# An expert mixer's weighted sum kept in one PSUM bank with its feature halves on two partition halves, and own rows and norm weights read by DMA

## The edit

The sum takes one bank: features 0 to 511 on partitions 0 to 63, features 512 to 1023 on partitions 64 to 127, each with a diagonal of 64 columns in place of 128. The freed bank joins the ring of PSUM banks. The own rows of x (each twice, 0.5 MB) and the norm's weights, broadcast to all partitions (0.5 MB), come by DMA into the last slot of the ring of rows (`XROW`, `GR`), in place of matmuls that transposed x and spread the weights. h is summed in two banks of the ring (`own_rows`), read there by ScalarE and VectorE, and summed a second time into the expert's bank (`kept_t`). The transposed h takes x through an identity matmul in `add_t`, in place of a GpSimd product that VectorE added. After the experts both halves of h are copied, then transposed four at a time, and the sum of squares of the two halves is joined by a matmul with `dup`.

```diff
...
 FOUND = TOPK // 2
-RING, DIAGS, H_ROW, VALUE_ROW = 6, 4, 3, 4
+RING, DIAGS, GAIN_ROW, VALUE_ROW = 6, 4, 5, 4
 PARTED = 2
-PSUM_RING = 6
+PSUM_RING = 7
+
+BY_BANK = (0, 1, 4, 5, 2, 3, 6, 7)
 WARM = 4
...
-    diag = [at(f"diag{j}", [P, P], c + 10 * KB + j * KB // 2) for j in range(DIAGS)]
+    diag = [at(f"diag{j}", [P, CHUNK], c + 10 * KB + j * KB // 4) for j in range(DIAGS)]
...
                     sp.wait_ge(s_x2l, 4)
                 elif n == BY_MIXED[1]:
                     sp.wait_ge(s_x2l, 4)
-                    sp.wait_ge(s_xi_moved, 1)
+                    sp.wait_ge(s_kept, 1)
                     sp.wait_ge(*ps.is_full(("q_t", 0, 1)))
                 elif n == BY_PARTS:
                     sp.wait_ge(*ps.is_full("og1"))
...
             sp.dma_start(keys_t[:].rearrange("p u n -> p (u n)"), ins["keys_t"]).then_inc(s_keys, 16)
             for n in (*range(U_OUT, U_WQ), BY_VALUES[0], BY_PARTS):
                 unit(n)
-            sp.dma_start(XI_IN[:].rearrange("p d t -> p (d t)"), ins["x_own_t"]).then_inc(s_xi, 16)
-            for n in (U_WQ + 1, BY_SPARE[0], U_WQ + 4, U_WQ + 5, LAST, *BY_KEYS, U_WQ + 6, U_WQ + 7, *BY_MIXED):
+            sp.dma_start(XI[:].rearrange("p d t -> p (d t)"), ins["x_own_t"]).then_inc(s_xi, 16)
+            for n in (U_WQ + 1, BY_SPARE[0], U_WQ + 4, U_WQ + 5, LAST):
+                unit(n)
+            sp.wait_ge(*ps.is_full("pv"))
+            for half in range(2):
+                sp.dma_start(XROW[half * CHUNK:(half + 1) * CHUNK, :], ins["x"][OWN:SEQ, :]).then_inc(s_rows, 16)
+            sp.dma_start(GR[:], ins["gain_ffn"].broadcast_to([P, D])).then_inc(s_rows, 16)
+            for n in (*BY_KEYS, U_WQ + 6, U_WQ + 7, *BY_MIXED):
                 unit(n)
             for half in range(2):
                 mine = slice(half * ND // 2, (half + 1) * ND // 2)
...
-            pool.wait_ge(s_xi, 16)
-            pool.wait_ge(*ps.is_full("wo2"))
-            nc.gpsimd.tensor_copy(XI[:], XI_IN[:]).then_inc(s_xi_moved, 1)
 ...
-                if j == H_ROW:
-                    pool.wait_ge(s_h0_used, 1)
+                if j == GAIN_ROW:
+                    pool.wait_ge(s_kept, 1)
-                        pool.wait_ge(*ps.was_read(f"gain{g}"))
+                        pool.wait_ge(*ps.was_read(f"h{g}"))
...
             def add_t(k):
-                fold_t(f"wo{k}_t", 5 + k).then_inc(*ps.made(f"wo{k}_t"))
+
+                pe.wait_ge(*ps.was_read(f"wo{k}"))
+                pe.wait_ge(*ps.is_free(f"wo{k}_t"))
+                o = ps.at(f"wo{k}_t")
+                mm(o[:, 0:P], ident[:], XI[:, 2 * k:2 * k + 2, :].rearrange("p d t -> p (d t)"), start=True, stop=False)
+                for i in range(2):
+                    last = mm(o[:, i * CHUNK:(i + 1) * CHUNK], R[buffer(5 + k)][:, i * P:(i + 1) * P], dup[:, 0:CHUNK],
+                              start=False, stop=(i == 1))
+                last.then_inc(*ps.made(f"wo{k}_t"))
+
+            def kept_t():
+
+                pe.wait_ge(*ps.all_read(PSUM_RING))
+                for g in range(2):
+                    mm(acc[g * CHUNK:(g + 1) * CHUNK, :], dup[:, 0:CHUNK], R2[g][:], start=True, stop=False)
+                for g in range(2):
+                    last = mm(acc[g * CHUNK:(g + 1) * CHUNK, :], ident[:, 0:CHUNK], XROW[:, g * SEQ:(g + 1) * SEQ], start=False,
+                              stop=False)
+                last.then_inc(s_kept, 1)
+
+            def own_rows(g):
+
+                pe.wait_ge(*ps.is_free(f"h{g}"))
+                for k in (2 * g, 2 * g + 1):
+                    pe.wait_ge(*ps.was_read(f"wo{k}"))
+                mm(ps.at(f"h{g}")[:], dup[:], R2[g][:], start=True, stop=False).then_inc(s_hmade, 1)
+                pe.wait_ge(s_rows, 48)
+                mm(ps.at(f"h{g}")[:], ident[:], XROW[:, g * SEQ:(g + 1) * SEQ], start=False, stop=True).then_inc(*ps.made(f"h{g}"))
             pe.wait_ge(s_m2, 1)
             halves("wo0", U_OUT, M2, 0, GLA_HEADS)
             halves("wo1", U_OUT + 1, M2, 0, GLA_HEADS)
             halves("wo2", U_OUT + 2, M2, 0, GLA_HEADS // 2)
+            pe.wait_ge(s_xi, 16)
             pe.wait_ge(s_m2, 2)
             pe.wait_ge(*ps.was_read("pv"))
             halves("wo0", U_OUT, M2, GLA_HEADS)
...
             halves("wo3", U_OUT + 3, M2, 0, ND // 2)
             add_t(2)
             halves("wo3", U_OUT + 3, M2, ND // 2)
+            own_rows(0)
             pe.wait_ge(s_x2l, 2)
             halves(("wq", 0, 0), U_WQ, X2, 0, ND // 2)
             add_t(3)
...
             key_scores(0)
-            pe.wait_ge(s_xi_moved, 1)
-            for g in range(2):
-                pe.wait_ge(*ps.all_read(PSUM_RING + g))
-                for half in range(2):
-                    for d in range(4):
-                        last = mm(acc[g][half * CHUNK:(half + 1) * CHUNK, d * P:(d + 1) * P], XI[:, 4 * g + d, :], ident[:],
-                                  start=(d == 0), stop=False)
-            for g in range(2):
-                for k in (2 * g, 2 * g + 1):
-                    pe.wait_ge(*ps.was_read(f"wo{k}"))
-                mm(acc[g][:], dup[:], R2[g][:], start=False, stop=True).then_inc(s_hmade, 1)
-
-            for g in range(2):
-                name = f"gain{g}"
-                pe.wait_ge(*ps.is_free(name))
-                for d in range(4):
-                    c = G_FFN + 4 * g + d
-                    last = mm(ps.at(name)[:, d * P:(d + 1) * P], gain_t[:, c:c + 1].broadcast_to([P, P]), ident[:],
-                              start=True, stop=True)
-                last.then_inc(*ps.made(name))
-
+            own_rows(1)
+            kept_t()
             for side in range(2):
                 query(1, 0, side)
-            for g in range(2):
-                pe.wait_ge(s_h0, g + 1)
-                last = mm(acc[g][:], ident[:], H0[:, g * SEQ:(g + 1) * SEQ], start=True, stop=False)
-            last.then_inc(s_h0_used, 1)
             pe.wait_ge(s_emb, 16 * KE)
             pe.wait_ge(s_pt_in, 16)
             embed()
...
                     pe.wait_ge(s_row[j % RING], 16 * (j // RING + 1))
                     pe.wait_ge(s_diag, j + 1)
                     for half in range(2):
-                        last = mm(acc[half][:], diag[j % DIAGS][:], row[j % RING][:, D + half * SEQ:D + (half + 1) * SEQ],
-                                  start=False, stop=(j == PAIRS - 1))
-                        if half or j == PAIRS - 1:
-                            last.then_inc(s_val, 1)
+                        last = mm(acc[half * CHUNK:(half + 1) * CHUNK, :], diag[j % DIAGS][:],
+                                  row[j % RING][:, D + half * SEQ:D + (half + 1) * SEQ], start=False, stop=(j == PAIRS - 1))
+                    last.then_inc(s_val, 1)
                     if r + 1 < ROUNDS:
                         if r and i < 4:
...
                             key_scores(r + 1)
-            for g in range(2):
-                pe.wait_ge(s_acc_d if g else s_acc_a, 1)
-                for d in range(4):
-                    last = nc.tensor.transpose(acc[g][:, d * CHUNK:(d + 1) * CHUNK],
-                                               H[0:CHUNK, (4 * g + d) * P:(4 * g + d + 1) * P], ident[0:CHUNK, 0:CHUNK])
+            pe.wait_ge(s_acc_a, 1)
+            pe.wait_ge(s_acc_d, 1)
+            pe.wait_ge(*ps.is_free("h_t1"))
+            for b in range(2):
+                for c in range(2):
+                    last = nc.tensor.transpose(h_t[b][:, c * P:(c + 1) * P], H[:, (2 * b + c) * P:(2 * b + c + 1) * P], ident[:])
                 last.then_inc(s_ht, 1)
             def squares(k):
...
                 fold_t(f"g{k}_t", 11 + k).then_inc(*ps.made(f"g{k}_t"))
             pe.wait_ge(s_x2l, 5)
-            halves("g0", U_GATE, X2, 0, ND // 2)
+            halves("g0", U_GATE, X2, 0, ND // 2, order=BY_BANK)
             pe.wait_ge(s_x2l, 6)
-            halves("g0", U_GATE, X2, ND // 2)
+            halves("g0", U_GATE, X2, ND // 2, order=BY_BANK)
+            pe.wait_ge(s_ssq, NT + 4)
+            pe.wait_ge(*ps.is_free("own_ssq"))
+            mm(ps.at("own_ssq")[:, 0:1], dup[:], ssq_half[:, 0:1], start=True, stop=True).then_inc(*ps.made("own_ssq"))
             halves("g1", U_GATE + 1, X2)
             halves("g2", U_GATE + 2, X2)
             halves("g3", U_GATE + 3, X2, 0, 2)
...
             for half in range(2):
                 query_t(0, half)
             for g in range(2):
-                act.wait_ge(s_hmade, g + 1)
-                A(H0[:, g * SEQ:(g + 1) * SEQ], acc[g][:], ACT.Copy).then_inc(s_h0, 1)
-            act.wait_ge(s_h0, 2)
-            own_norm(NT, H0, XF[:])
+                act.wait_ge(*ps.is_full(f"h{g}"))
+                A(XF[:, g * SEQ:(g + 1) * SEQ], ps.at(f"h{g}")[:], ACT.Square, accum_out=ssq_half[:, g:g + 1]).then_inc(s_ssq, 1)
+            act.wait_ge(s_ssq, NT + 2)
+            A(rms[:, 0:2], ssq_half[:], ACT.Copy, accum_out=ssq[:, NT:NT + 1]).then_inc(s_ssq, 1)
+            act.wait_ge(s_ssq, NT + 3)
```

(100 more changed lines are left out.)

## What the kernel has to compute

```python
def rms_norm(x, g):
    xf = x.astype(jnp.float32)
    y = xf * lax.rsqrt(jnp.mean(xf * xf, axis=-1, keepdims=True) + RMS_EPS)
    return (y * g.astype(jnp.float32)).astype(x.dtype)
...
    def block(xb):                       # peer_ffn: 8 heads, 128 x 128 keys, 16 experts of each head
...
        gate = jax.nn.softmax(top, axis=-1)
        act = jnp.einsum('thkd,td->thk', u_tab[e], xb).astype(jnp.float32)
        hid = (gate * jax.nn.gelu(act, approximate=False)).astype(xb.dtype)
        return jnp.einsum('thk,thkd->td', hid, v_tab[e])
...
        h = h + jnp.concatenate([o_gla, o_att], axis=-1) @ w_out[i]
        h = h + peer_ffn(rms_norm(h, norm_ffn[i]), peer_wq[i], peer_subkeys[i], peer_u[i], peer_v[i])
        gate = jax.nn.sigmoid(rms_norm(h, norm_ple[i]) @ w_ple_gate[i])
        h = h + (p[i] @ w_ple[i]) * gate
    return rms_norm(h, final_norm)
```

## Baseline

| | before |
| --- | --- |
| time, median of 3 runs (lowest to highest) | 381.27 us (379.68 to 384.01) |
| profiled execution: its own time | 380.49 us |
| span of its slowest core (all cores) | 378.7 us (374.3 to 378.7) |
| mean granted TensorE clock of the cores | 0.951 to 0.967 |
| busy share: TensorE, VectorE, ScalarE, GpSimd | 82%, 67%, 34%, 28% |
| DMA | 104.50 MB, mean 276 GB/s |

### Its profile

The page is one execution under the profiler, slowest core; times in us unless marked ns, Lnnn a source line. Parts: engine busy times, 40 slices in busy tenths (PEclk is TensorE's granted clock), DMA queues, the critical chain, the costliest instruction groups (busy, mean ns, idle before and its releaser), DMA issues.

```text
span 378.7 us, 4564 instructions; the slowest of 8 cores (374.3 to 378.7 us)
## 1 busy us (share of the span) xinstructions
PE 308.7 (82%) x1568; PEld 213.8 (56%) x1568; DVE 252.7 (67%) x683; ACT 128.0 (34%) x243; POOL 105.8 (28%) x106
## 2 busy tenths in 40 slices
PE   4999998389999998997667797667996696665795
PEld 2788898379999998782222463222752232222284
DVE  0765188899755474945877557975778866886514
ACT  3674159352665352420030000314010304440063
POOL 3220008640000000334334324335332432434004
PEclk9999999869999999999989999999996989999998
DMA  7999515170899986899999999999999999999600
GB/s 172 321 352 323 221 51 215 41 293 0 278 332 319 345 311 211 292 288 332 347 339 343 347 344 341 345 314 317 337 337 347 344 334 348 344 343 286 257 0 28
DMA packets 17541, 104.50 MB, mean 276 GB/s; under 512 B 2416, under 2 KB 3568, under 8 KB 6384
## 3 DMA queue, kind: packets, MB, share of 16 engines
q0 software_dynamic: 9504, 67.11, 52.3%
q1 hardware_dynamic: 8016, 37.12, 29.1%
HBM read 103.96 MB, written 0.26 MB: 275 GB/s over the span
## 4 chain that ended last, share of the span: by engine, by line
PE 49%; DMA 23%; DVE 17%; ACT 5%; issue 3%; POOL 0%; DVEq 0%; SPq 0%; ACTq 0%; POOLq 0%
DMA expert_row<-uv,expert 19%; PE bank L613 9%; PE bank L827 9%; DVE expert_row L1434 6%; PE bank L779 4%; PE bank L573 4%; PE bank L575 4%; PE bank L574 4%; PE bank L585 3%; PE bank L586 3%; DMA expert_row<-uv,last_expert_parts 3%; DVE diag L1439 2%; DVE hit L1412 2%; DMA gains_t<-gains_t 2%; PE bank L596 1%
## 5 line engine op out<-in xcount | busy, mean ns | idle before, releaser
L827 PE MATMUL bank<-expert_row,diag 128*128 128x512 f32 x256 | 128.4, 633 | 50.0 <-DVE diag L1439 49.6
L827 PEld LDWEIGHTS bank<-expert_row,diag 128*128 128x128 f32 x256 | 45.9, 196 | 123.8 <-issue 122.3
L534 POOL DMA_INDIRECT expert_row<-uv,expert x62 | 69.8, 1126 | 128.9 <-PE bank L827 107.9
L1434 DVE SCALAR_TENSOR_TENSOR expert_row<-expert_row,xf 128x1024 f32<-128x1024 f32 x64 | 78.1, 1221 | 27.2 <-DMA expert_row<-uv,expert 26.9
L1057 ACT ACTIVATE gelu<-acts 128x1 f32<-128x1 f32 x64 | 13.0, 203 | 151.7 <-DVE expert_row L1434 151.6
L1439 DVE TENSOR_SCALAR diag<-dup,gelu,gate 128x128 f32<-128x128 f32 x64 | 26.7, 418 | 27.1 <-ACT gelu L1057 26.4
L1111 DVE TENSOR_TENSOR w_low<-w_raw,w_high 128x2048 fp32r<-128x2048 f32 x9 | 24.4, 2719 | 5.9 <-ACT w_high L889 5.9
L573 PE MATMUL bank<-w_high,xg_t_high 128*128 128x256 f32 x96 | 27.6, 287 | 0.0
L575 PE MATMUL bank<-w_high,xg_t_low 128*128 128x256 f32 x96 | 27.1, 283 | 0.0
L574 PE MATMUL bank<-w_low,xg_t_high 128*128 128x256 f32 x96 | 27.1, 283 | 0.0
L889 ACT ACTIVATE w_high<-w_raw 128x2048 fp32r<-128x2048 f32 x11 | 20.8, 1905 | 6.1 <-DMA w_raw<-weights 3.1
(11 more groups left out here) (256 smaller groups left out, 559.8 us busy)
## 6 DMA issues: line engine op xcount, KB each, us to landing
w_raw<-weights SPq DMA_DIRECT2D x18, 1024.0 KB, 10.2
x_t_first_weights<-first SPq DMA_DIRECT2D x8, 640.0 KB, 12.8
x_rows<-x SPq DMA_DIRECT2D x4, 512.0 KB, 18.9
w_raw_mixed<-weights SPq DMA_DIRECT2D x2, 1024.0 KB, 6.5
w_ple<-w_ple SPq DMA_DIRECT2D x2, 512.0 KB, 6.1
keys_t<-keys_t SPq DMA_DIRECT2D x1, 1024.0 KB, 6.4
w_raw_row<-weights SPq DMA_DIRECT2D x1, 1024.0 KB, 12.9
w_raw_part<-weights SPq DMA_DIRECT2D x2, 512.0 KB, 11.2
```

Source lines behind the costliest of these rows:

```text
L534: nc.gpsimd.indirect_dma_start(row[j % RING][:], None, ins["uv"], bass.IndirectOffsetOnAxis(ap=expert[:, j:j + 1], axis=0)).then_inc(s_row ...
L827: last = mm(acc[half][:], diag[j % DIAGS][:], row[j % RING][:, D + half * SEQ:D + (half + 1) * SEQ], start=False, stop=(j == PAIRS - 1))
L1434: V_.scalar_tensor_tensor(out=u, in0=u, scalar=1.0, in1=XF[:], op0=ALU.mult, op1=ALU.mult, accum_out=acts[:, j:j + 1]).then_inc(s_dot, 1)
```

## Expected

The prediction took the 64 expert rows to be bound by DMA (share 0.98 at 342 GB/s). Its terms, -1 +0.5 +0.5 +0.3, summed to +0.3 us, giving 381.5 us, range 376.5 to 385.5.

## Timing with the edit

The edit cost 2.2% of the run time.

The changed kernel took 390.66 us (median of 4 runs, 387.84 to 396.81) against 380.88 us before (median of 4); the ratio is 1.022, with an interval of 1.012 to 1.032. The forecast was 381.5 us. Some executions fall into a slower state, in which the cores of one die have a lower clock; the one of 396.81 us is such a run, and ratios and differences here leave these out (the median of the other three is 389.26 us).

What follows compares the result with a forecast made beforehand.

Steps and rivals of the forecast that it cites:

- halving TensorE's columns: In the 64 expert rows, bound by DMA: fewer columns free row buffers sooner for a full queue, at most 1 us gained.
- strongest way to another side: Faster, 376.5 us: halves overlap, H0 no longer holds gathers 3 to 5, early-freed buffers fill DMA; over 1% faster, chance 0.28.
- slower: Whole kernel: the case of a time more than 1% above the kernel before, chance 0.28.
- the start: Ahead of the rows: less TensorE work against a later first expert index and weight load, net -1 to +2 us.
- up to 2 us: At 150 to 155 us: second mixed weight load waits for kept_t, some 5 us later; up to 2 us of DMA idle.
- 2 to 3 were forecast: Ahead of the rows: TensorE loses more matmul work than it gets, so it reaches the rows some 2 to 3 us earlier.
- 0.7 was forecast: Ahead of the rows: own_rows(0) before the first query projection delays the first expert index by about 0.7 us.
- the added 1.05 MB: Near the attention's end: own rows twice and gain broadcast push weight loads into 140 to 145 us, costing 0 to 1 us.
- The ending: Tail after the rows: overlap saves about 0.9 us, but copies precede transposes and a table load moves: 0 to +1.5 us.

## Looking back

### Why the prediction was wrong

The forecast was 381.5 us, about no change, and the kernel took 390.66 us, 2.2% more by the ratio (interval 1.2 to 3.2%).

**The main cause is TensorE's clock.** With the sum in one bank the two 64-column halves of a row overlap: a row takes 1.08 us of TensorE in place of 1.96, while the rows still come at the pace of DMA (67 MB of rows; DMA share 0.98 at 342 GB/s before). From 165 to 170 us of the changed kernel TensorE was busy 2.25 of 5 us at the granted clock of 1.00 (before, all 5), and in the next 10 us the clock was at 0.58, falling to its lower level of 1.2 GHz. While it was low a row took 1.98 us and sixteen query matmuls 3.61 us in place of 1.73; the stretch from the last rows' matmuls to the end took 25.1 us in place of 21.6. When nothing was changed but zero matmuls that keep TensorE busy after each row, the kernel (with one load also freed in both) went from 386.44 to 381.34 us, and the cores' mean clock from 0.77 to 0.79 back to 0.96 to 0.97: 5.1 us, the larger part of the loss. Putting back the two banks with 128-column diagonals alone also brought back the clock (0.95 to 0.97) and took 384.4 us.

The Trainium skill ("TensorE: Matmul & The Clock Gate", Part 1: The HAM clock gate) says that a monitor of TensorE's activity picks between a full and a half clock. The two rows of 1.08 and 1.98 us and the return of the clock under added matmuls agree.

**Where those 5.1 us lie.** The profiled executions without and with the zeros have spans of 386.3 and 379.9 us, 6.4 us apart. Of these, 3.5 us are the ending (25.3 against 21.8 us); the other 2.9 us have gone by before the last rows' matmuls begin (361.04 against 358.14 us). From 200 to 250 us, with blocks of query matmuls twice as long between the rows, DMA's share is 0.94 without the zeros and 0.99 with them, an estimated 2.5 us of its time (0.05 of 50 us): row buffers come free late. In the changed kernel seven of the eight cores show the same: in one of the two stretches that hold query blocks (200 to 250 and 250 to 300 us) the clock was 0.56 to 0.60 and DMA's share 0.91 to 0.97, and wherever it was 0.70 to 0.78 the share was 0.98 to 1.00.

**The step that failed: that halving TensorE's columns only frees row buffers sooner, for a queue that is already full, with at most 1 us gained.** The stage is bound by DMA, as the forecast said, but it was priced as if the clock were fixed; a change of the clock was a term put at nothing without a reason. The clock row of the page before stands at 9 almost throughout, and the rows' 128-column matmuls were what held it there: with them put back the clock came back, and so it did with zeros in their place. Work that seldom set the pace kept up the speed of work that did. Nor was the expected gain seen: with the clock held, one bank with zeros (ratio 1.010, 1.007 to 1.012) and the two banks put back (1.011, 1.009 to 1.014) came out alike. Since the zeros take back the TensorE time that the halves saved, what the halves alone would gain at the full clock stays open.

The forecast's strongest way to another side was the faster one, that halves which overlap and buffers that come free early fill DMA. The overlap came, 1.08 us a row, and it was this that let the clock fall. The forecast gave "slower" a chance of 0.28, but none of its terms was the clock.

**The step that was mis-sized: the start, "-1 to +2 us", of which "up to 2 us" from a weight load.** The load of the second mixed weight unit waited for the second sum of h: its queue stood 7.5 us in place of 2.5, the 5 us that the forecast had estimated. From 150 to 155 us the DMA share fell to 0.44 (0.92 before) and from 155 to 160 us to 0.46 (0.83 before). Without that wait the share was 0.97 from 150 to 155 us, and the kernel gained 2.8 us with the clock held (384.13 to 381.34 us); the forecast had taken +0.5 us for the whole stretch. TensorE came to the first row 1.1 us earlier (167.06 against 168.12 us), where 2 to 3 were forecast. The first expert row's fetch started at 154.31 us in place of 152.98, a delay of 1.3 us where 0.7 was forecast; in four variants of the changed kernel that keep the order of these matmuls the delay was 0.4 to 1.6 us.

**The step that held, as far as the runs show: the added 1.05 MB.** It went into 140 to 145 us, whose DMA share rose from 0.32 to 1.05. From 135 to 145 us DMA moved an estimated 3.05 MB in place of 2.05 (from 211 and 398 GB/s against 279 and 131). With zeros added and the load's wait taken out the kernel stands at 381.34 us, ratio 1.003 (1.001 to 1.005): all that is left for the added bytes, the later first fetch, the new ending and the zeros themselves is about 1 us. How it is shared among them was not taken apart.

**The ending: "0 to +1.5 us".** At the full clock it was 21.8 us against 21.6 before, so the copies and the sum of squares by way of TensorE cost nearly nothing; the 3.5 us are the clock's.

### What to carry to other kernels

Before TensorE work is made cheaper in a stage that waits for DMA, look at the clock row and ask what holds it up: if the work to be cut does, the matmuls in between and the start of the stage behind it may run at half speed, as they did here. A cheap test is to put idle work back (here zeros times a tile at hand, 5.1 us gained) and look at the clock. A wait that only orders a load against work it shares nothing with costs what DMA could have moved meanwhile; read the DMA share of the few microseconds around it.

### What the runs showed of the hardware that was not expected

Two matmuls of 64 columns into the two partition halves of one bank overlap nearly fully in f32: 1.08 us for a pair where two of 128 columns took 1.96. The Trainium skill ("TensorEngine Tiling (Array Packing)", Theoretical Speedup) gives a speedup of up to 2 for such a pair. The trace shows 1.8 at the full clock, and no gain at all in what the row took (1.98 us) once the clock had fallen.

Matmuls whose weights are all zero, added beside the real ones, held the clock: it was 0.98 and 1.00 from 200 to 250 us in the two kernels that had them, against 0.57 and 0.60 in the two that did not.
